# A fused hybrid block with a routed MoE: the second half of the scatter moved, the router and the first projection reordered, one row of the layer norm brought by transfer

### What does this kernel compute?

```python
proj = x @ w_in                               # q, k, v, z, b, a, sq, sk, sv, gate_a, gate_b
o_a = deltanet_branch(dq, dk_, dv_, dz, db, da, conv_w, dn_a_log, dn_dt_bias, dn_norm_w)
o_b = stick_breaking_attention(sq, sk, sv)
merged = sigmoid(gate_a) * (o_a @ p_a) + sigmoid(gate_b) * (o_b @ p_b)
x = layer_norm(ALPHA * x + merged @ w_out, ln1_g, ln1_b)

aff = sigmoid(x @ w_router)                   # 16 experts in 4 groups of 4
sel = aff + router_bias                       # best group by its top-2 sum, then the top 2 in it
combine = weights of the two chosen experts, aff normalised to a sum of 1

h = silu(x @ w_gate[e]) * (x @ w_up[e]) * combine[e]      # per expert e, width 512
ffn = sum over e of h @ w_down[e]
out = layer_norm(ALPHA * x + ffn, ln2_g, ln2_b)
```

### What does the change do?

It touches three places.

- First projection block: the products of the first half of its columns are ordered by kind (high times high, low x times high, high times low) within k = 0-1, 2-3 and 4-7, each kind with its own wait, instead of all three kinds k by k.
- Router: the second token tile's logits for k = 4 to 7 are accumulated directly (`last_logits`); `rank_of_four` uses three VectorE instructions instead of four; `SEL` is made in two halves; the first gather goes token tile by token tile; the rows of g are applied to `r2` before the first expert pair, and the rows of b come by one transfer of `ln1_b` to all 128 partitions instead of the products of `residual_rows(1)` that stood between the first pair's two gate halves.
- Expert pairs: the second half of the scatter of the pair before (`scatter(prev, 1)`) stands behind the up products instead of between gate and up, and the gather of the next pair stands behind hid's transposes. VectorE adds that half after it has made hid; `SELT` is made after that. The banks of the scatter are other ones.

```diff
+SCATTER_BANKS = (5, 6, 2, 7)
...
-    t[:, C_JLT:C_JLT + 16] = (ij % 4 < ij // 4)
+    t[:, C_JLT:C_JLT + 16] = np.where(ij % 4 < ij // 4, -np.finfo(np.float32).tiny, 0.0)
...
+        brow = place("brow", [P, D], R_B[3])
...
-            pe.wait_ge(xl_sb, 2)
...
-            for k in range(KD):
-                if k == 4:
-                    pe.wait_ge(xl_sb, 4)
-                for sub in range(2):
-                    project(0, 0, sub, range(k, k + 1))
+            def first_products(half, ks, hi, lo):
+
+                def product(w, x, k, **ends):
+                    for sub in range(2):
+                        last = mm(bank[2 * sub][:, 0:S], s8(w, 0)[:, k, sub * P:(sub + 1) * P], x[:, k, :],
+                                  **{"start": False, "stop": False, **ends})
+                    return last
+
+                pe.wait_ge(*hi)
+                pe.wait_ge(xh_sb, 2 * half + 2)
+                for k in ks:
+                    product(whi, xh, k, start=(k == 0))
+                pe.wait_ge(xl_sb, 2 * half + 2)
+                for k in ks:
+                    product(whi, xl, k)
+                for k in ks:
+                    if k in lo:
+                        pe.wait_ge(*lo[k])
+                    last = product(wlo, xh, k, stop=(k == KD - 1))
+                if ks[-1] == KD - 1:
+                    last.then_inc(halves_used, 1)
+
+            first_products(0, range(0, 2), (hi_first, 1), {0: (lo_first, 1)})
+            first_products(0, range(2, 4), (hi_first, 2), {2: (lo_first, 2)})
+            first_products(1, range(4, KD), (hi_done, 1), {4: (lo_vector, 1), 6: (lo_pool, 1)})
...
-            def residual_rows(i):
+            def rows_of_g():
 
                 for k in range(KD):
-                    at = i * KD + k
-                    last = mm(quad(bank[3 + 2 * i + k // 4], k % 4), cst[0:2 * KD, at:at + 1].to_broadcast([2 * KD, P]),
+                    last = mm(quad(bank[3 + k // 4], k % 4), cst[0:2 * KD, k:k + 1].to_broadcast([2 * KD, P]),
                               gbrow[0:2 * KD, :], start=True, stop=True)
                 last.then_inc(router_psum, 1)
...
+            def last_logits():
+
+                for k in range(4, KD):
+                    if k % 2 == 0:
+                        pe.wait_ge(x1t_sb, 4 + k % 4 // 2)
+                    mm(logits_at[1], x1T[:, k, P:2 * P], gw[:, k, 0:NE], start=(k == 4), stop=False)
...
-            keep_clock(2, **clock)
-            logits_by_fours(1, 0)
-            keep_clock(3, **clock)
-            logits_by_fours(1, 1)
-            keep_clock(3, **clock)
+            logits_by_fours(1, 0, range(1))
+            keep_clock(1, **clock)
+            last_logits()
             logits(1)
-            pe.wait_ge(x1t_sb, 4)
-            residual_rows(0)
-
-            keep_clock(20, **clock)
+            pe.wait_ge(x1t_sb, 5)
+            rows_of_g()
+
+            keep_clock(6, **clock)
...
+            def gather_first():
+
+                for ks in ((0, 2), (1, 3)):
+                    for t in range(TT):
+                        pe.wait_ge(sel_sb, t + 1)
+                        for kt in ks:
+                            o = bank[5 + kt // 2][:, kt % 2 * S:kt % 2 * S + S]
+                            for x1 in (x1h, x1l):
+                                last = mm(o, x1[:, t, kt * P:(kt + 1) * P], SEL[:, t, :],
+                                          start=(t == 0 and x1 is x1h), stop=(t == TT - 1 and x1 is x1l))
+                last.then_inc(xg_psum, 2)
...
-            pe.wait_ge(sel_sb, 2)
-            pe.wait_ge(x1l_sb, 2)
-            gather_half(0, 2)
             pe.wait_ge(x1l_sb, 3)
+            gather_first()
+            pe.wait_ge(x1l_sb, 4)
             gather_half(1, 2)
             pe.wait_ge(comb_sb, 1)
             gather_weights(0)
...
-                    places = [(bank[[2, 7, 5, 6][2 * o + t]], slice(t * P, (t + 1) * P)) for t in range(TT)]
+                    places = [(bank[SCATTER_BANKS[2 * o + t]], slice(t * P, (t + 1) * P)) for t in range(TT)]
...
                 gate(0)
                 pe.wait_ge(xgb_sb, pos + 1)
-                if first:
-                    residual_rows(1)
-                else:
+                if not first:
                     scatter(prev, 0)
                 gate(1)
-                if not first:
-                    scatter(prev, 1)
                 pe.wait_ge(cg_sb, pos + 1)
                 if not first:
                     pe.wait_ge(yl_sb, pos * 2)
@@ -1164,21 +1198,20 @@
                     pe.wait_ge(r2_sb, 2)
                 up(0)
                 up(1)
-                if n:
-                    if first:
-                        pe.wait_ge(r2_sb, 3)
-                    pe.wait_ge(sc_done, pos * 4)
-                    pe.wait_ge(sel_sb, pos + 2)
-                    gather_half(0, n)
+                if not first:
+                    scatter(prev, 1)
                 for c_ in range(2):
                     hid_transposed(c_)
                 if n:
+                    pe.wait_ge(sel_sb, pos + 2)
+                    pe.wait_ge(sc_done, prev * 4 + 2)
+                    gather_half(0, n)
+                    if n == 2:
+                        pe.wait_ge(sc_done, prev * 4 + 4)
                     gather_half(1, n)
                 if kind != "last":
                     pe.wait_ge(comb_sb, pos + 2)
                     gather_weights(0 if n else P)
-                if first:
-                    pe.wait_ge(r2_sb, 3)
                 pe.wait_ge(ht_sb, pos * 2 + 1)
...
+            act.dma_start(brow[:, :], row(ln1_b)).then_inc(ln_in, 16)
...
                 a_(silu_g[:, :], bank[0], ACT.Silu).then_inc(silu_sb, 1)
-                if n:
-                    for e in range(2):
-                        act.wait_ge(used[e], pos * 6 + 4)
-                    gathered(pos + 1, n)
                 act.wait_ge(ht_psum, pos * 2 + 2)
                 for c_ in range(2):
                     nc.scalar.copy(ht[:, 2 * c_:2 * c_ + 2, :], quads(bank[0])[:, 2 * c_:2 * c_ + 2, :]).then_inc(ht_sb, 1)
+                if n:
+                    gathered(pos + 1, n)
                 if kind != "last":
+                    act.wait_ge(selt_sb, pos + 1)
                     weight_column(pos + 1)
                 if not first:
                     act.wait_ge(sc_psum, pos * 4)
+                else:
+                    act.wait_ge(r2_sb, 3)
...
-                cmp = spare[:, 0:32 * n].rearrange("p (m i c j) -> p m i c j", i=4, c=2, j=4)
-                v.tensor_tensor(cmp[:, :, :, 0, :], other, own, ALU.is_gt)
-                steps.then(v.tensor_tensor(cmp[:, :, :, 1, :], other, own, ALU.is_equal))
-                eq = cmp[:, :, :, 1, :]
-                steps.then(v.tensor_tensor(eq, eq, jlt.rearrange("p (i j) -> p i j", i=4).unsqueeze(1)
-                                           .to_broadcast([P, n, 4, 4]), ALU.mult))
-                steps.then(v.tensor_reduce(dst, spare[:, 0:32 * n].rearrange("p (q j) -> p q j", j=8), AX_X, ALU.add))
+
+                d = spare[:, 0:16 * n].rearrange("p (m i j) -> p m i j", i=4, j=4)
+                steps.then(v.tensor_tensor(d, other, own, ALU.subtract))
+                steps.then(v.tensor_tensor(d, d, jlt.rearrange("p (i j) -> p i j", i=4).unsqueeze(1)
+                                           .to_broadcast([P, n, 4, 4]), ALU.is_gt))
+                steps.then(v.tensor_reduce(dst, spare[:, 0:16 * n].rearrange("p (q j) -> p q j", j=4), AX_X, ALU.add))
...
-            place_tokens(rk3[:, :, 0:4], 2)
-            x1_low(1)
+            for t in range(TT):
+                v.tensor_tensor(SEL[:, t, :].rearrange("p (e s) -> p e s", e=4),
+                                iota[:, 1:CAP + 1].unsqueeze(1).to_broadcast([P, 4, CAP]),
+                                rk3[:, t, 0:4].unsqueeze(2).to_broadcast([P, 4, CAP]), ALU.is_equal).then_inc(sel_sb, 1)
+            x1_low(1, 1)
...
+            def halves(t):
+                return r2[:, t, :].rearrange("p (b n) -> p b n", b=2)
+
+            dve.wait_ge(router_psum, 7)
+            dve.wait_ge(x1l_sb, 4)
+            for t in range(TT):
+                ins = v.scalar_tensor_tensor(halves(t), halves(t), ALPHA, psum[:, 3:5, :], ALU.mult, ALU.mult)
+            ins.then_inc(r2_sb, 1)
+
+            def residual():
+                dve.wait_ge(ln_in, 16)
+                dve.wait_ge(r2_sb, 2)
+                for t in range(TT):
+                    ins = v.scalar_tensor_tensor(r2[:, t, :], brow[:, :], ALPHA, r2[:, t, :], ALU.mult, ALU.add)
+                ins.then_inc(r2_sb, 1)
...
-                if not first:
-                    for m in (2, 3, 0, 1):
-                        o, t = m // 2, m % 2
+
+                def added(o):
+                    for t in range(TT):
+                        m = 2 * o + t
                         dve.wait_ge(sc_psum, prev * 4 + (m + 1))
                         rs = r2[:, t, o * 512:(o + 1) * 512]
```

(54 more changed lines are left out.)

### What did one profiled run look like?

How to read it: one execution, slowest core, us unless ns; L and a number is a source line. 1 busy time by engine, 2 the same in 40 slices (tenths; PEclk the granted TensorE clock), 3 DMA queues, 4 the chain that set the end, 5 groups by cost and what they waited for, 6 DMA issues and landing times.

```text
span 475.4 us, 8010 instructions
## 1 busy us (share of the span) xinstructions
PE 456.2 (96%) x3367; PEld 327.0 (69%) x3367; DVE 240.8 (51%) x430; ACT 176.6 (37%) x231; POOL 75.3 (16%) x46
## 2 busy tenths in 40 slices
PE   8999999999999999999999999999999999999880
PEld 5899989889898999997785446353645346373430
DVE  3589685876675634788664742131323131231237
ACT  4655578496777666642331102100120101110010
POOL 0743433151432143312000000000000000000001
PEclk9999999999999999999999999999999999999996
DMA  8955757734322442859999999999999999999962
GB/s 257 329 185 168 265 193 252 247 104 151 120 90 90 125 143 90 284 197 405 406 390 383 399 393 406 401 393 409 387 409 396 403 406 397 396 408 387 393 240 88
DMA packets 72642, 137.68 MB, mean 290 GB/s; under 512 B 5088, under 2 KB 23840, under 8 KB 72608
## 3 DMA queue, kind: packets, MB, share of 16 engines
q1 hardware_dynamic: 69424, 136.32, 78.1%
q10 hardware_dynamic: 3184, 0.86, 0.9%
HBM read 136.13 MB, written 1.05 MB: 289 GB/s over the span
## 4 chain that ended last, share of the span: by engine, by line
PE 86%; DMA 5%; DVE 4%; ACT 2%; issue 1%; SPq 0%; DVEq 0%; ACTq 0%
PE psum L613 12%; PE psum L1091 11%; PE psum L614 11%; PE psum L615 11%; PE psum L1073 10%; PE psum L1112 10%; PE psum L1038 4%; DMA wexp<-in_w_up_dram 3%; PE psum L1126 2%; DMA wraw<-in_w_in_dram 2%; PE psum L1144 2%; PE psum L1129 1%; PE psum L691 1%; PE psum L708 1%; PE psum L621 1%; PE psum L957 1%
## 5 line engine op out<-in xcount | busy, mean ns | idle before, releaser
L613 PE MATMUL psum<-xh,whi 128*128 128x256 f32 x288 | 83.5, 290 | 1.4 <-DVE wlo L1692 1.0
L1563 POOL TENSOR_TENSOR wlo<-wraw,whi 128x512 fp32r<-128x512 f32 x30 | 62.5, 2084 | 126.4 <-ACT whi L1231 112.6
L614 PE MATMUL psum<-xl,whi 128*128 128x256 f32 x288 | 81.4, 283 | 0.0
L615 PE MATMUL psum<-xh,wlo 128*128 128x256 f32 x288 | 81.4, 283 | 0.0
L1622 DVE TENSOR_TENSOR wlo<-wraw,whi 128x1536 fp32r<-128x1536 f32 x28 | 52.7, 1887 | 20.8 <-ACT whi L1231 20.8
L1231 ACT CAST whi<-wraw 128x2048 fp32r<-128x2048 f32 x28 | 53.4, 1908 | 16.3 <-DMA wraw<-in_w_in_dram 16.0
L1091 PE MATMUL psum<-wexp,xg 128*64 128x256 f32 x512 | 57.2, 381 | 1.5 <-DMA wexp<-in_w_up_dram 1.5
L1073 PE MATMUL psum<-wexp,xg 128*64 128x512 f32 x256 | 58.1, 596 | 0.0
L613 PEld LDWEIGHTS psum<-xh,whi 128*128 128x128 f32 x288 | 55.1, 191 | 3.4 <-issue 1.6
L614 PEld LDWEIGHTS psum<-xl,whi 128*128 128x128 f32 x288 | 55.2, 192 | 0.2 <-issue 0.2
L615 PEld LDWEIGHTS psum<-xh,wlo 128*128 128x128 f32 x288 | 55.1, 191 | 0.0
(11 more groups left out here) (345 smaller groups left out, 737.5 us busy)
## 6 DMA issues: line engine op xcount, KB each, us to landing
wexp<-in_w_gate_dram SPq DMA_DIRECT2D x31, 1024.0 KB, 14.8
wexp<-in_w_down_dram SPq DMA_DIRECT2D x29, 1024.0 KB, 14.8
wexp<-in_w_up_dram SPq DMA_DIRECT2D x28, 1024.0 KB, 14.0
wraw<-in_w_in_dram SPq DMA_DIRECT2D x20, 1024.0 KB, 5.2
wraw<-in_w_out_dram SPq DMA_DIRECT2D x4, 1024.0 KB, 4.9
wexp<-in_w_up_dram SPq DMA_DIRECT2D x8, 512.0 KB, 11.0
wexp<-in_w_down_dram SPq DMA_DIRECT2D x6, 512.0 KB, 10.2
wraw<-in_p_b_dram SPq DMA_DIRECT2D x2, 1024.0 KB, 5.4
```

The lines of the kernel that those rows point to most:

```text
L613: mm(o, wh, vh, start=start, stop=False)
L614: mm(o, wh, vl, start=False, stop=False)
L615: return mm(o, wl, vh, start=False, stop=stop)
L1563: nc.gpsimd.tensor_tensor(wlo[:, s, LO_CUT:], raw_half(n)[:, LO_CUT:], whi[:, s, LO_CUT:].bitcast(F32), ALU.subtract).then_inc(lo_pool, 1)
```

### What were the times without the change?

| | |
|---|---|
| time, median of 3 runs | 477.18 us (477.08 to 478.08) |
| the profiled execution: time / span | 478.26 us / 475.4 us |
| TensorE busy | 456.2 us, 96% of the span |
| VectorE / ScalarE / GpSimd busy | 240.8 / 176.6 / 75.3 us |
| granted TensorE clock, mean | 0.991 |
| bytes moved, mean rate over the span | 137.68 MB, 290 GB/s |
| chain that ended last | PE 86%, DMA 5%, DVE 4%, ACT 2%, issue 1% |

### What was expected?

TensorE was taken to bound the first projections, TensorE and saturated DMA the expert pairs. From 477.2 us, -0.8 us for the first block and +0.5 us for the scatter gave 476.9 us, between 475.2 and 478.2 us in 8 of 10 cases.

### What happened to the run time?

The kernel needs nearly the same time, 0.44% less.

The changed kernel took 475.9 us, median of 22 runs (475.08 to 477.81), against 478.08 us (476.48 to 481.83) in as many runs of the kernel before: ratio 0.9956, 95% interval 0.9942 to 0.997, so about 2.1 us less. Ratios leave out executions in a slower state; there was one, of the kernel before beside the last two experiments. The profiled execution has a span of 473.3 us, 2.1 us less than before.

A forecast was written before the change was run, and what follows sets the result against it.

The forecast's parts named there:

- The DMA engines are at nine tenths or more from 214 us on, so what is saved in front of the last weights is lost in waiting: Expert pairs, 214 to 451 us: transfers bind, so TensorE's lead of some 2 to 3 us mostly becomes waiting.
- this idle time would grow before the last up products: Last up products: TensorE's idle time there, 1.5 us before, grows by the 2 to 3 us it gets ahead.
- The 2 to 3 us come through in full, 474.5 us: Expert pairs, surprise: the saturated stream has slack and TensorE's lead counts, 474.5 us; no chance of its own given.
- The first block gives 0.8 us: First projection block: ordered by kind, the second half's products start about 0.8 us earlier, -0.8 us.
- every later stage moves with it: Behind the first block: everything moves by its 0.8 us, the start of the saturated stretch too.
- The scatter's second half costs 0.5 us at the end: Last pair: four scatter products, 1.1 us, stand between up and transposes where TensorE waited some 0.6 us: about +0.5 us.
- b's transfer costs nothing: Transfer of b's rows, 0.5 MB: issued near 198 us, before the saturated stretch, so it should cost nothing.
- A few tenths from the ranking: Router: the ranking brings TensorE a few tenths of a us, part of its 2 to 3 us lead.

The follow-up runs named there:

- the last two experiments: Changed kernel with products sized like those for b's rows added in the third pair, ratio 0.9943; changed kernel with the last pair's scatter in its old place, 0.9944.

### Why the prediction came out as it did

The prediction gave 476.9 us (475.2 to 478.2 us), thought a change within 0.2% the likeliest, and gave "faster" 0.30. The time, 475.9 us, lies in the range; the direction is the one of its sum, but the size is not: -2.1 us measured against -0.3 us. The level agrees partly by luck: the sum started from 477.2 us, the median of three executions, and the kernel before took 478.1 us in the 22 beside the changed kernel. Its terms taken from there give 477.8 us, 1.9 us above the measured time.

**The main cause.** The weights of the expert pairs come in one stream of transfers from about 208 us to the last up weights near 447 us, and it sets the end. The bytes of the weights did not change. But the stream ran dry once, near 257 us: the loads that follow wait for the slots of the first pair's second gate half, and TensorE freed them too late. At 257 to 259 us the kernel before moved 240 GB/s, the changed kernel 414 GB/s; the load that ends the gap was issued at 256.73 and 253.73 us. Relative to the start of the stream that is 1.5 us sooner: the products that spread b's rows over the partitions (1.98 us) no longer stand between that pair's gate halves, while the first gate half itself came 0.6 us later after the start of the stream (246.79 against 247.66 us, where the start had come 1.48 us sooner), as the clock had fallen in the router. With the products for b's rows left out of the kernel before, the time fell by 1.4 us (ratio 0.9971); made twice there, the DMA engines nearly stopped for 4 us and the time rose by 3.0 us (1.0061); put back into the changed kernel, they took it to 0.9995 of before, while the same products in the third pair cost nothing (0.9943, span 473.4 against 473.3 us).

**The clock decides how large the gap is.** In the profile of the kernel before TensorE's clock stayed at its upper level through the router; in the profiles of three variants with the same router it fell, and the first gate half began 39.8 us after the start of the stream instead of 38.3 us. One of them, with only the first block's order changed, is the kernel before from the stream on, and its gap was 1.9 us instead of 0.8 us. In the changed kernel the clock fell too, and yet its first gate half began at 38.9 us, so the changed router is worth 0.9 us at a fallen clock. It is needed there: without b's rows alone, a gap of 0.9 us was left at 251 to 255 us, in the loads that wait for the first gate half. The changed router was not run by itself.

How often the clock falls can be read from the timed executions, each of which has its span and mean granted clock on record. The mean is 0.991 in the profile where the clock held and 0.987 in that with only the first block's order changed, where it fell. Sorted by it (an inference, as these executions have no rows), median spans in us, with the number of executions:

| | mean clock 0.990 to 0.992 | 0.986 to 0.988 |
|---|---|---|
| the kernel before | 474.8 (15 of 34) | 476.6 (17 of 34) |
| only the first block's order | 474.2 (5 of 12) | 475.5 (7 of 12) |
| only b's rows left out | 474.05 (6 of 12) | 474.65 (4 of 12) |

Two of the 34 lie outside both groups, which do not overlap (474.4 to 475.2 and 475.8 to 477.4 us). Leaving b's rows out is worth 0.75 us where the clock held, which is the gap of 0.8 us in the profile, and 1.95 us where it fell, nearly the whole 1.98 us of the products. By the profiles with a fallen clock the gap accounts for 1.0 us of that (1.9 to 0.9 us); the rest is open. The changed kernel had means of 0.978 to 0.985 in all 22 executions and a median span of 474.1 us: 0.7 us less than the kernel before where its clock held, and 2.5 us less where it fell. The 34 were timed apart from these 22.

Point by point:

- *The DMA engines are at nine tenths or more from 214 us on, so what is saved in front of the last weights is lost in waiting.* This is the step that failed, and it put the gap in the stream at nothing. The digits are means over 11.9 us, and 9 stands for 90% or more: 0.8 us lost in one slice still printed a 9. The row of rates below them on the page of the kernel before gave a hint, 383 GB/s in the 22nd slice (249.6 to 261.5 us), the lowest until the last loads:

```profile
GB/s 257 329 185 168 265 193 252 247 104 151 120 90 90 125 143 90 284 197 405 406 390 383 399 393 406 401 393 409 387 409 396 403 406 397 396 408 387 393 240 88
```

  The step was right for every place but one. In the changed kernel TensorE's idle time before up weights rose from 1.5 to 5.2 us, and 2 us more of work in the third pair vanished in it. That this idle time would grow before the last up products was wrong in place: there it is 1.62 us, and the rest stands before three earlier ones.
- *The 2 to 3 us come through in full, 474.5 us* was named as a surprise. About 0.8 us by the two profiles came through; where the clock fell, leaving out b's rows alone brought 1.95 us.
- *The first block gives 0.8 us.* Right in mechanism. In the two profiles the stream began 1.48 us sooner, but 0.86 us of that is a first piece of weights that landed sooner in that execution. At equal landing the order is worth 0.62 us in the changed kernel and up to 0.80 us in the other profiles that have it; alone it measured 1.0 us (0.9979), with an interval from 2.1 us less to no effect. That every later stage moves with it holds only if the first pair moves too: in that run's profile the clock fell, the first pair came no sooner, and the start was lost in a larger gap (1.9 us).
- *The scatter's second half costs 0.5 us at the end.* Right: 24.51 us from the last up products to the end of the chain, against 24.06 us. With it put back to its old place in the last pair alone, 0.34 us of it returned.
- *b's transfer costs nothing.* No cost shows: it was issued at 196.8 us and landed 6.7 us later, ahead of the stream's first load at 207.88 us, and with the stream's gap taken off, its stretch from the first load to the last up weights is no longer than before (237.8 against 238.0 us).
- *A few tenths from the ranking.* The pick of the experts was made 1.0 us sooner by the changed router, beyond the earlier start (2.48 us in the two profiles, less 1.48 us). Then the clock cost more than that: at 238 to 242 us it was granted 0.50 instead of 1.00, and the first gate half began only 0.87 us sooner than before.

**Sum.** In the two profiles: -1.48 us to the start of the stream, -0.99 us in it, +0.45 us behind it, together -2.0 us of the 2.1 us between the spans. The timed -2.1 us can't contain the luck of the landing of one execution, and it mixes the two cases of the clock. By the rows the parts are about -0.7 us for the first block's order, +0.45 us for the scatter, and for the gap -0.7 us where the clock held (0.8 to 0.1 us) and -1.8 us where it fell (1.9 to 0.1 us): together -1.0 us and -2.1 us, where the sorted executions gave -0.7 us and -2.5 us. The 0.3 to 0.4 us between them stay open.

The spans of all eight profiles bear the account out. The gap is taken as the time lost against 405 GB/s in those one-microsecond stretches from 248 to 266 us that moved under 380 GB/s: 0.8 us before, 1.9 us with the first block's order alone, 0.9 us without b's rows, 5.2 us with them twice, 0.1 us in the changed kernel, 2.3 us with the products put back into it, none with them in the third pair, and 0.2 us with the last scatter early. Span less start of the stream less gap is then 265.2, 265.4, 265.1, 265.4, 265.3, 265.8, 265.5 and 265.2 us.

### What carries over to other kernels?

Where a ring of buffers feeds a saturated stream, look for the first reuse of a slot: ahead of it lies a burst of loads into free buffers, and if what is in flight has landed before the first slot is freed, the stream runs dry, however busy it is on average. Look at the rate there by single microseconds, not by a digit of the page. In this kernel work on the consumer ahead of that point counted up to the size of the gap (2 us of products taken out brought 0.75 us with a gap of 0.8 us, and 1.95 us where the clock had fallen and the gap was larger), and behind it nothing; at the end it counted again, 0.34 us of 0.45 us, up to the landing of the last down weights. So the same products could be moved from a place where they cost to one where they did not. And sort timed executions by their mean granted clock before comparing medians: here one program has two groups of spans, 1.8 us apart.

### What did the runs show of the hardware?

TensorE's clock fell although its records show it busy. The changed kernel, by stretch:

```profile
234.00:236.00 2.00, 2.00 (x19) 1.97 (x19) 0.64 (x4) 0.73 (x4) 0.49 (x1) 1.00 1.06 388
236.00:238.00 2.00, 2.00 (x16) 1.88 (x15) 1.74 (x9) 1.94 (x2) 0.00 (x0) 0.83 1.05 385
238.00:242.00 4.00, 3.87 (x19) 3.58 (x17) 3.38 (x12) 0.00 (x0) 0.00 (x0) 0.50 1.05 387
```

Ahead of the fall stood transposes, the router's narrow logits and the products for g's rows, which use 16 of 128 partitions. With b's rows made twice it fell a second time, right behind 3.76 us of such products. The Trainium skill ("TensorE: Matmul & The Clock Gate", "The HAM clock gate") ties the clock to how busy the engine has been and names two levels, 1.2 and 2.4 GHz. The rows agree with the levels, 0.50 and 1.00 of full speed, but the records have the engine busy for 2.00 of 2.00 us while it fell. Which of these products let it fall was not tried. The same program can hold the clock in one execution and lose it in the next: by their mean clocks 15 of 34 executions of the kernel before held it and 17 did not.

In the changed kernel the transfers moved 399 GB/s on average from 290 to 450 us, and up to 414 GB/s in the stretches above; nearly all of it was read from HBM (136.65 of 138.20 MB over the whole run). The Trainium skill ("DMA: Bandwidth & Descriptors", "Specifications") states a limit of about 358 GB/s from HBM for a core and a ceiling of 435 GB/s for the fabric; under "Measured" the same page calls the 358 GB/s what each core gets when both cores of an HBM domain stream. The trace of this one core lies above the first and below the second.
